# Block inverses by doubling: whole 128x128 products, or only the rows and columns that are not zero

## The edit

At b = 16, W stays as it is, and R and P multiply only the columns that carry something, four results packed 64 columns apart in the PSUM bank. At b = 32 and 64, W, R and P multiply only the blocks that are not zero; the result stands at the bank's first partitions, and VectorE writes it to its place as it empties the bank: at 32 into a new buffer WN (set to zero once), at 64 into the upper half of RBM, which P then reads. Subtraction in the place of addition takes the sign out of the mask, and only the mask for 16 is left. The tables of durations for the scheduler and the waits between groups follow: W of a group waits no longer for the P before it; VectorE's write into WM or WN waits for the last P of the same b; the reload of RBM waits for P at 64 instead of W at 64.

```diff
@@ scheduler
-                w.append((P, ('lv', u, tg - 2, 64, 'W') if tg >= 2 else ('lv', u - 1, tg + 2, 64, 'W')))
+                w.append((P, ('lv', u, tg - 2, 64, 'P') if tg >= 2 else ('lv', u - 1, tg + 2, 64, 'P')))
...
-w_order = [(u, tg, b) for u in range(8) for tg in range(4) for b in LEVELS]
-w_before = {x: w_order[i - 1] if i else None for i, x in enumerate(w_order)}
+
+w_before = {(u, tg, b): (u - (tg == 0), (tg - 1) % 4, b) if u + tg and b < 64 else None
+            for u in range(8) for tg in range(4) for b in LEVELS}
+LV_PE = {(16, 'W'): 0.95, (16, 'R'): 0.72, (16, 'P'): 0.85, (32, 'W'): 0.5, (32, 'R'): 0.28, (32, 'P'): 0.5,
+         (64, 'W'): 0.5, (64, 'P'): 0.5}
+LV_DVE = {(16, 'W'): 0.7, (16, 'R'): 0.4, (16, 'P'): 0.45, (32, 'W'): 0.5, (32, 'R'): 0.25, (32, 'P'): 0.5,
+          (64, 'W'): 0.42, (64, 'P'): 0.45}
@@ TensorE
+        def mm4p(what, lh, rh, m, n):
+
+            b = bank(PSR, *what)
+            for j in range(4):
+                out = b[0:m, 64 * j:64 * j + n]
+                if len(rh[j].shape) == 3:
+                    out = v3(out, rh[j].shape[1])
+                ins = pe.matmul(out, lh[j], rh[j], start=True, stop=True)
+            put(ins, *what)
+
+        def even(x, c):
+            return x.rearrange("p (k a c) -> p k a c", a=2, c=c)[:, :, 0, :]
+
+        def odd(x, c):
+            return x.rearrange("p (k a c) -> p k a c", a=2, c=c)[:, :, 1, :]
...
-                mm4(('lv', u, tg, b, 'W'), nt, rb)
+                if b == 32:
+                    bk = bank(PSR, 'lv', u, tg, b, 'W')
+                    for j in range(4):
+                        for i in (0, 64):
+                            ins = pe.matmul(bk[0:32, 64 * j + i // 2:64 * j + i // 2 + 32], nt[j][:, 32 + i:64 + i],
+                                            rb[j][:, i:i + 32], start=True, stop=True)
+                    put(ins, 'lv', u, tg, b, 'W')
                 else:
+                    mm4p(('lv', u, tg, b, 'W'), [x[:, 64:128] for x in nt], [x[:, 0:64] for x in rb], 64, 64)
...
-                mm4(('lv', u, tg, b, 'R'), pb, wm)
+                if b == 16:
+                    mm4p(('lv', u, tg, b, 'R'), [x[:, 0:96] for x in pb], [even(x[:, 0:96], 16) for x in wm], 96, 48)
+                else:
+                    mm4p(('lv', u, tg, b, 'R'), [x[:, 32:64] for x in pb], [x[:, 0:32] for x in wn], 32, 32)
+            elif b == 16:
+                mm4p(('lv', u, tg, b, 'P'), [x[:, 0:112] for x in wm], [odd(x, 16) for x in pb], 112, 64)
+            elif b == 32:
+                mm4p(('lv', u, tg, b, 'P'), wn, [odd(x, 32) for x in pb], 64, 64)
             else:
-                mm4(('lv', u, tg, b, 'P'), wm, pb)
+                mm4p(('lv', u, tg, b, 'P'), [x[:, 64:128] for x in rb], [x[:, 64:128] for x in pb], 64, 64)
@@ VectorE
-                tt(v3(WM, 4), v3(ps, 4), NM[b].unsqueeze(1).to_broadcast([128, 4, 128]), ALU.mult, 'lv', u, tg, b, what)
+                if b == 16:
+                    tt(v3(WM, 4), v3(ps, 4), NM.unsqueeze(1).to_broadcast([128, 4, 128]), ALU.mult, 'lv', u, tg, b, what)
+                elif b == 32:
...
+                    done(dve.tensor_copy(wn[32:64, :, 0:32], sm[0:32, :, 0:32]), 'lv0', u, tg, b, what)
+                    done(dve.tensor_copy(wn[96:128, :, 32:64], sm[0:32, :, 32:64]), 'lv', u, tg, b, what)
+                else:
...
+                    done(dve.tensor_copy(rb[64:128, :, 64:128], sm[0:64, :, 0:64]), 'lv', u, tg, b, what)
...
+            if what == 'R':
+                if b == 16:
+                    e = [bass.AP(rb.tensor, rb.offset, [[rb.ap[0][0], 96], [128, 4], [32, 3], [1, 16]]),
+                         bass.AP(ps.tensor, ps.offset, [[ps.ap[0][0], 96], [64, 4], [16, 3], [1, 16]])]
+                else:
+                    e = [rb[32:64, :, 0:32], sm[0:32, :, 0:32]]
+                tt(e[0], e[0], e[1], ALU.subtract, 'lv', u, tg, b, what)
+            elif b == 16:
+                e = tl(PBM, tg, 512)[0:112, :].rearrange("p (k a c) -> p k a c", a=2, c=16)[:, :, 1, :]
+                tt(e, e, v3(ps[0:112, 0:256], 16), ALU.subtract, 'lv', u, tg, b, what)
+            elif b == 32:
+                for i in (0, 1):
+                    e = pb[64 * i:64 * i + 32, :, 64 * i + 32:64 * i + 64]
+                    tt(e, e, sm[32 * i:32 * i + 32, :, 32 * i:32 * i + 32], ALU.subtract, 'lv' if i else 'lv0', u, tg, b, what)
             else:
-                tt(ev[0], ev[0], ev[1], ALU.add, 'lv', u, tg, b, what)
+                e = pb[0:64, :, 64:128]
+                tt(e, e, sm[0:64, :, 0:64], ALU.subtract, 'lv', u, tg, b, what)
```

More of the change, by code:

```diff
@@ L388, in plan_gdn @@
                 w = [(S, ('rbl', u, tg), 4.5), (V, ('nt', u, tg))] if b == 16 else [(V, ('lv', u, tg, b // 2, 'R'))]
+                p.add(P, ('lv', u, tg, b, 'W'), LV_PE[b, 'W'], r, w, 'R', (V, ('lv', u, tg, b, 'W')))
+                w = [(P, ('lv', u, tg, b, 'W'))]
                 if w_before[u, tg, b]:
                     w.append((P, ('lv', *w_before[u, tg, b], 'P')))
-                p.add(P, ('lv', u, tg, b, 'W'), 0.95, r, w, 'R', (V, ('lv', u, tg, b, 'W')))
-                w = [(P, ('lv', u, tg, b, 'W'))]
-                p.add(V, ('lv', u, tg, b, 'W'), 0.7, r, w)
+                p.add(V, ('lv', u, tg, b, 'W'), LV_DVE[b, 'W'], r, w)
                 pb = [(S, ('pbl', u, tg), 4.5)] if b == 16 else [(V, ('lv', u, tg, b // 2, 'P'))]
                 if b < 64:
-                    p.add(P, ('lv', u, tg, b, 'R'), 0.95, r, [(V, ('lv', u, tg, b, 'W'))] + pb, 'R', (V, ('lv', u, tg, b, 'R')))
-                    p.add(V, ('lv', u, tg, b, 'R'), 0.45, r, [(P, ('lv', u, tg, b, 'R'))])
+                    p.add(P, ('lv', u, tg, b, 'R'), LV_PE[b, 'R'], r, [(V, ('lv', u, tg, b, 'W'))] + pb, 'R', (V, ('lv', u, tg, b, 'R')))
+                    p.add(V, ('lv', u, tg, b, 'R'), LV_DVE[b, 'R'], r, [(P, ('lv', u, tg, b, 'R'))])
                 w = [(V, ('lv', u, tg, b, 'W'))] + pb
@@ L400, in plan_gdn @@
                     w.append((P, ('lv', u, tg, b, 'R')))
-                p.add(P, ('lv', u, tg, b, 'P'), 0.95, r, w, 'R', (V, ('lv', u, tg, b, 'P')))
-                p.add(V, ('lv', u, tg, b, 'P'), 0.45, r, [(P, ('lv', u, tg, b, 'P'))])
+                p.add(P, ('lv', u, tg, b, 'P'), LV_PE[b, 'P'], r, w, 'R', (V, ('lv', u, tg, b, 'P')))
+                p.add(V, ('lv', u, tg, b, 'P'), LV_DVE[b, 'P'], r, [(P, ('lv', u, tg, b, 'P'))])
         r = period(u, a)
@@ L944, in build @@
     MASKT = {'p': Z.take("maskt_p", 128), 's': Z.take("maskt_s", 128)}
-    NM = {b: Z.take("nm%d" % b, 128) for b in LEVELS}
+    NM = Z.take("nm", 128)
+    WN = Z.take("wn", 256)
     I16 = Z.take("i16", 256)
@@ L1338, in lv @@
             rb = [tl(RBM[tg % 2], i) for i in range(4)]
-            wm = [tl(WM, i) for i in range(4)]
+            wm, wn = [tl(WM, i) for i in range(4)], [tl(WN, i, 64) for i in range(4)]
             if what == 'W':
@@ L1343, in lv @@
                     pe.wait_ge(*C.at('gram', u, tg))
-                else:
-                    pe.wait_ge(*C.at('lv', u, tg, lvprev(u, tg, b), 'R'))
-                mm4(('lv', u, tg, b, 'W'), nt, rb)
+                    mm4(('lv', u, tg, b, 'W'), nt, rb)
+                    return
+                pe.wait_ge(*C.at('lv', u, tg, lvprev(u, tg, b), 'R'))
+                if b == 32:
[5 more added lines that the diff above has]
+                    put(ins, 'lv', u, tg, b, 'W')
+                else:
+                    mm4p(('lv', u, tg, b, 'W'), [x[:, 64:128] for x in nt], [x[:, 0:64] for x in rb], 64, 64)
             elif what == 'R':
@@ L1352, in lv @@
                     pe.wait_ge(*C.at('lv', u, tg, lvprev(u, tg, b), 'P'))
-                mm4(('lv', u, tg, b, 'R'), pb, wm)
-            else:
-                if b == 64:
-                    pe.wait_ge(*C.at('lv', u, tg, b, 'W'))
-                    pe.wait_ge(*C.at('lv', u, tg, lvprev(u, tg, b), 'P'))
-                mm4(('lv', u, tg, b, 'P'), wm, pb)
+                if b == 16:
[6 more added lines that the diff above has]
+                mm4p(('lv', u, tg, b, 'P'), wn, [odd(x, 32) for x in pb], 64, 64)
+            else:
+                pe.wait_ge(*C.at('lv', u, tg, b, 'W'))
+                pe.wait_ge(*C.at('lv', u, tg, lvprev(u, tg, b), 'P'))
+                mm4p(('lv', u, tg, b, 'P'), [x[:, 64:128] for x in rb], [x[:, 64:128] for x in pb], 64, 64)
         def ks(u, t):
@@ L2382, in lv @@
             dve.wait_ge(*C.at('ps', 'lv', u, tg, b, what))
+            rb, pb, sm = v3(RBM[tg % 2], 4), v3(tl(PBM, tg, 512), 4), v3(ps[:, 0:256], 4)
             if what == 'W':
@@ L2385, in lv @@
                     dve.wait_ge(*C.at('ps', 'lv', *w_before[u, tg, b], 'P'))
-                tt(v3(WM, 4), v3(ps, 4), NM[b].unsqueeze(1).to_broadcast([128, 4, 128]), ALU.mult, 'lv', u, tg, b, what)
-            else:
[L2389 to L2396, removed]
-                tt(ev[0], ev[0], ev[1], ALU.add, 'lv', u, tg, b, what)
+                if b == 16:
```

(28 more changed lines are left out.)

## The computation

```python
def gated_delta_chunked(q, k, v, g, beta, S0):
    ...
    low = jnp.where(strict, jnp.einsum('nbhid,nbhjd->nbhij', kb, kc) * decay, 0.0)
    amat = low + jnp.eye(c, dtype=low.dtype)
    rhs = jnp.concatenate([vc * bc[..., None], kb * jnp.exp(G)[..., None]], axis=-1)
    sol = lax.linalg.triangular_solve(amat, rhs, left_side=True, lower=True, unit_diagonal=True)
    u, w = sol[..., :dv], sol[..., dv:]
    ...
    def step(S, inp):
        u_i, w_i, qk_i, qd_i, kd_i, gl_i = inp
        v_new = u_i - jnp.einsum('bhcd,bhde->bhce', w_i, S)
        ...
```

## Baseline

| what | value |
|---|---|
| median of 3 runs | 3025.53 us (3021.26 to 3324.58) |
| profiled execution, its own time | 3015.07 us |
| its span, slowest core | 3013.3 us (cores: 2984.3 to 3013.3) |
| mean granted TensorE clock, slowest core | 0.931 |
| TensorE matmul (PE) busy | 2694.1 us (89%), 18700 instructions |
| TensorE weight load (PEld) busy | 1836.0 us (61%) |
| VectorE (DVE) busy | 1547.5 us (51%), 3450 instructions |
| ScalarE (ACT) busy | 885.9 us (29%) |
| chain that ended last | PE 79%, DMA 7%, DVE 6%, issue 3% |
| of it, the helper `mm4` (L1188) | 9% |

### Its profile

One profiled execution on the slowest core, in us unless ns is written; L12 is line 12 of the kernel. 1 busy time (PEld: TensorE's weight loads), 2 busy tenths in 40 slices (PEclk: granted clock), 3 DMA queues, 4 the chain that ended last, 5 costly groups with the idle time before them and its releaser, 6 DMA issues.

```text
span 3013.3 us, 57080 instructions; the slowest of 8 cores (2984.3 to 3013.3 us)
## 1 busy us (share of the span) xinstructions
PE 2694.1 (89%) x18700; PEld 1836.0 (61%) x18700; DVE 1547.5 (51%) x3450; ACT 885.9 (29%) x2288; POOL 228.1 (8%) x217
## 2 busy tenths in 40 slices
PE   3769999999998978988789599799999999999995
PEld 2557888888887757766666454445444454444442
DVE  3666777777776547768554322532333323333236
ACT  4734465554554433444321101100000000000003
POOL 2000000000000000000021100011100111001100
PEclk9789999999999979999767779799999999999997
DMA  9253254244333435454455952477545774467723
GB/s 234 81 85 62 55 85 67 61 75 67 77 59 61 62 34 55 50 63 56 123 151 168 213 129 77 75 84 81 62 41 70 85 84 57 43 70 84 84 30 126
DMA packets 517416, 250.42 MB, mean 83 GB/s; under 512 B 364649, under 2 KB 488453, under 8 KB 513418
## 3 DMA queue, kind: packets, MB, share of 16 engines
q0 software_dynamic: 307152, 105.00, 31.9%
q1 hardware_dynamic: 209982, 141.78, 19.1%
HBM read 302.02 MB, written 49.71 MB: 117 GB/s over the span
## 4 chain that ended last, share of the span: by engine, by line
PE 79%; DMA 7%; DVE 6%; issue 3%; ACT 2%; SPq 1%; DVEq 0%; POOL 0%; ACTq 0%; POOLq 0%
PE pb L1228 12%; PE pb L1641 11%; PE pb L1645 11%; PE pb L1653 11%; PE pb L1188 9%; PE pb L1618 4%; PE pb L1262 4%; PE pb L1182 2%; DMA sst_s<-hn 1%; SPq L2883 1%; DMA xs<-xin 1%; PE pb L1371 1%; PE pb L1378 1%; PE pb L1433 1%; PE pb L1366 1%
## 5 line engine op out<-in xcount | busy, mean ns | idle before, releaser
L1228 PE MATMUL pb<-hT,w 128*128 128x348 bf16 (+1 forms) x2976 | 498.8, 315 | 14.6 <-DVE K L2159 6.8
L2156 DVE TENSOR_TENSOR fft<-sil,pb 128x512 bf16<-128x512 f32 x132 | 73.2, 554 | 609.6 <-PE pb L1645 609.6
L1228 PEld LDWEIGHTS pb<-hT,w 128*128 128x128 bf16 x2976 | 292.2, 99 | 150.1 <-issue 16.5
L1641 PE MATMUL pb<-h2t,wg 128*128 128x512 bf16 (+1 forms) x2112 | 364.7, 326 | 1.3 <-DVE h2t L2156 1.3
L1645 PE MATMUL pb<-h2t,wu 128*128 128x512 bf16 (+1 forms) x2112 | 364.7, 326 | 0.0
L1653 PE MATMUL pb<-wd,fft 128*128 128x512 bf16 x1584 | 343.6, 379 | 7.1 <-DVE fft L2156 7.1
L2135 ACT ACTIVATE sil<-pb 128x512 f32<-128x512 f32 x132 | 64.8, 491 | 935.2 <-PE pb L1641 935.2
L2156 DVE TENSOR_TENSOR x<-x,pb 128x512 f32<-128x512 f32 x396 | 271.9, 688 | 84.1 <-PE pb L1653 81.4
L1641 PEld LDWEIGHTS pb<-h2t,wg 128*128 128x128 bf16 x2112 | 179.3, 98 | 170.1 <-issue 1.6
L1645 PEld LDWEIGHTS pb<-h2t,wu 128*128 128x128 bf16 x2112 | 178.9, 98 | 166.1
L1653 PEld LDWEIGHTS pb<-wd,fft 128*128 128x128 bf16 x1584 | 154.2, 98 | 193.0 <-issue 8.7
(11 more groups left out here) (372 smaller groups left out, 3870.3 us busy)
## 6 DMA issues: line engine op xcount, KB each, us to landing
w<-w_in POOLq DMA_DIRECT2D x52, 512.0 KB, 7.9
wd<-w_down POOLq DMA_DIRECT2D x11, 2048.0 KB, 19.8
wg<-w_gate POOLq DMA_DIRECT2D x44, 512.0 KB, 7.9
wu<-w_up POOLq DMA_DIRECT2D x44, 512.0 KB, 10.5
xs<-xin SPq DMA_DIRECT2D x17, 1024.0 KB, 7.2
xs<-xin SPq DMA_DIRECT2D x36, 256.0 KB, 2.5
y<-wd SPq DMA_DIRECT2D x9, 1024.0 KB, 3.9
gbc<-GRd SPq DMA_DIRECT2D x32, 256.0 KB, 3.6
```

The costliest lines, as they stand in the source:

```text
L1228: ins = pe.matmul(b[:, 0:n + 4], W3[:, kc, :], hT3[:, kc, t0:t0 + n + 4], start=(kc == 0), stop=(kc == 15))
L1641: ins = pe.matmul(b[:, 0:n], wg[:, kc, :], H2T3[:, kc, t0:t0 + n], start=(kc == 0), stop=(kc == 15))
L2156: done(dve.tensor_tensor(out, a, b, op), *what)
```

## A guess before measuring

It took TensorE to bound the kernel from about 190 to 1060 us. Saving 2.7 us a group gave 87 us over 32 groups, about 57 of them expected at the end: 2968 us, range 2932 to 3012.

## Timing with the edit

The kernel now needs 0.81% more time.

| | before | after |
|---|---|---|
| median of the runs | 3023.3 us | 3044.43 us |
| ratio, 95% interval | 1 | 1.0081 [1.0047, 1.0115] |
| profiled execution, its own time (span) | 3015.07 us (3013.3) | 3038.26 us (3036.7) |
| granted clock, slowest core | 0.931 | 0.920 |
| chain that ended last: PE, DVE, issue | 79%, 6%, 3% | 75%, 8%, 5% |

A forecast was written before the change was run, and what follows sets the result against it.

The forecast's parts named there:

- What TensorE no longer does in this stage should come off the end, until the waits between the small steps show.: From about 190 to 1060 us TensorE was taken as the bound, so its saved work, 87 us, should shorten the kernel.
- new waits between the small steps: In the eight-step chain of each group, shorter TensorE steps would leave more waits open, one reason for 57 of 87 us.
- With some loss of clock.: Part of the rival only: some loss of clock beside 28 us of added TensorE steps, ending at about 3065 us.
- The rival: Weight loads cost the same for few columns; doubled step at 32 adds 28 us; about 3065 us; no chance of its own.
- the loosened mask buffer: Dependence between successive groups is loosened, but each group's chain keeps its eight hand-overs with VectorE; no size given.
- 87 us was forecast: TensorE's small steps over 32 groups: 4.4 us a group in place of 7.1, 2.7 us less each.
- Scaling a step by the larger of its weight and moved columns: Estimated TensorE steps: 0.67 and 0.78 us at 16; 0.45, 0.22 and 0.45 at 32; 0.45 and 0.45 at 64.
- VectorE was judged rightly: VectorE gains almost nothing: narrower partitions do not help, 0.41 us for 64 against 0.42 for 128.

## Looking back

### Why the prediction was wrong

**The main cause.** The time got 0.8% longer, where about 57 us less was forecast, because the change also changed the order in which the engines' instructions are issued: the scheduler works it out from a table of durations, and the change put shorter ones there. With the changed instructions issued in the old order the kernel took 0.9928 [0.9891, 0.9964] of the time before, with the new order 1.0081 [1.0047, 1.0115]. So of the 81 us between forecast and result about 46 are the order; the other 35 are missing in the old order too, where 22 us of the 57 came off.

A large part of what the new order costs is clock. The inverses feed the recurrence, a chain of small products that carries the DeltaNet state along the tokens, from about 200 us to the end of the stage near 1080 us. TensorE runs out of other work between its steps, and after such gaps it is granted 1.2 GHz. Time at 1.2 GHz between 200 and 1100 us rose from 58 to 100 us in the old order and to 137 us in the new one. With products that nobody reads put into those gaps, the changed kernel did 59 us more work on TensorE, spent 24 us at 1.2 GHz and took 0.9966 [0.9932, 1.0000] of the time before.

**"What TensorE no longer does in this stage should come off the end, until the waits between the small steps show."** This step failed. It read 193 of 200 us busy as a bound by TensorE's work. On the chain the steps of the inverse got shorter by 2.0 us a group, 64 us over 32 groups. But from 200 us to the end of the stage TensorE's idle time rose by 42 us (48.6 to 90.3), and 79 us more at half the clock (51.4 to 130.4) lose, by an estimate, about 40 us of full-speed work. These two make 81 us and eat up the saving: by this sum the stage ends 17 us later, and it ended 13.5 us later. In the old order the same sum is 17 us of idle time and 16 us of clock (31 us more at 1.2 GHz), which leaves 31 of the 64 us; the stage ended 21 us earlier.

**The kind of wait.** The prediction looked for new waits between the small steps. Those stayed small: the largest was 1.9 us in all before and 1.4 us after, between 200 and 950 us on core 0. The waits that grew are those of the recurrence: the four largest went from 23 to 49 us in the same stretch. More of them had been filled before.

**"With some loss of clock."** The prediction named the clock only in its rival, behind weight loads that would cost the same for few columns. In the two stretches that it read, the granted clock stood at 0.98 and 0.99, and nothing in its sum asked what it would be once TensorE had gaps. Over 200 to 1100 us on core 0 it went from 0.97 to 0.92.

**The order.** The prediction put the new order at nothing: it took the loosened mask buffer for a detail and did not speak of the durations. They are the part of the change that lost the time: 1.5%. In this stage the new order ends 34 us later than the old one with the gaps left idle, and 18 us later with the gaps filled in both, so roughly half of its cost remains when the clock is kept up; that split stands on one profiled execution of each. Why the new order is worse by that half is not settled. Nor is it known whether the durations or the loosened chain of waits did it: the scheduler gives another order for either of them alone, and no run took them apart.

**The size of the freed work.** 87 us was forecast. Steps that lie on the chain came to about 5.1 us a group, where 4.4 was forecast and 7.1 stood before, so 64 us over 32 groups; the records, which run on while the next instruction has begun, shrank by 79 us (276 to 197 between 200 and 1100 us on core 0). Scaling a step by the larger of its weight and moved columns was right for both steps at 16 (1.44 us against 1.45) and too low for 32 and 64 columns (0.61 us against 0.45 for a step at 64). VectorE was judged rightly: 112 partitions took 419 ns and 64 took 409 ns, against 416 ns for 128 before, and its total did not fall (1547.5 and 1550.7 us).

**The rival.** The strongest way to the other side was that weight loads cost the same for few columns, so that the doubled step at 32 would add a whole step and no other would get shorter than 0.89 us. They are shorter: the doubled step took 0.62 us, and a mean record of a weight load 116 ns for 32 columns, 148 for 64, 192 for 128. That the time did go to the other side is no merit of this rival.

### What to carry to other kernels

When engine orders come from a scheduler fed with durations, a change of durations is a second change: issue the new instructions in the old order once, and judge the two apart. Where TensorE at 97% busy hides a chain of hand-overs between engines, ask what will stand in the gaps once its work shrinks; here such gaps cost their own length and then a stretch at the lower clock. Read the granted clock in windows of a few microseconds before and after, beside the busy times.

### What the runs showed of the hardware

Work that nobody needs paid for itself: 59 us of products that nobody reads, put into gaps of TensorE, made the changed kernel 1.1% faster, as time at 1.2 GHz between 200 and 1100 us fell by 113 us. The gaps ahead of a fall of the clock were short here: between 659 and 664 us in the changed kernel TensorE stood idle three times, for 0.9, 1.4 and 1.2 us, and from 664 to 668 us the clock was 0.50.

The float32 weight loads of the inverse products get shorter with fewer columns, but not in proportion. TensorE's weight loads in the changed kernel, 190 to 1100 us on core 0 (busy us, mean ns of one):

```profile
L1194 PEld LDWEIGHTS pb<-rbm,ntm 128*128 128x128 f32 x256 | 31.2, 192 | 1.2 <-issue 0.2
...
L1204 PEld LDWEIGHTS pb<-wm,pbm 128*96 128x96 f32 x256 | 26.0, 170 | 2.3 <-issue 0.8
L1374 PEld LDWEIGHTS pb<-rbm,ntm 128*32 128x32 f32 x512 | 19.5, 116 | 8.2 <-issue 6.8
L1204 PEld LDWEIGHTS pb<-rbm,ntm 128*64 128x64 f32 x256 | 18.9, 148 | 4.4 <-issue 3.2
```

From 32 to 128 columns a record grows by 76 ns, 0.8 ns a column, on a part of about 90 ns that stays. The Trainium skill, page "TensorE: Matmul & The Clock Gate", section "LDWEIGHTS (loading the stationary operand)", lets the time go with the number of columns alone; the growth by columns agrees with it, and the constant part of the records does not.
